# A two-block transformer on one core: the last embedding products moved behind the gate's, and two reorderings on VectorE

### What does this kernel compute?

```python
# first block, layer l
mod = (c_act @ w_ada[l] + b_ada[l])[:, None, :]
sh_m, sc_m, g_m, sh_f, sc_f, g_f = jnp.split(mod, 6, axis=-1)
h = x * (1.0 + sc_m) + sh_m
mix = token_mixers(h, w_in[l], w_out[l], ...)
x = layer_norm(DEEPNORM_ALPHA * x + (1.0 + g_m) * mix, ln_mix_g[l], ln_mix_b[l])
h = x * (1.0 + sc_f) + sh_f
...
# second block, end of layer l
x = x + rmsnorm(f, g_post_ffn[l])
e = p[l] @ w_ple_up[l]                       # 256 tokens, 256 -> 1024
g = jax.nn.sigmoid(rmsnorm(x, g_ple_gate[l]) @ w_ple_gate[l])
x = x + rmsnorm(e * g, g_ple_post[l])
```

### Which lines change?

In the last layer only one product of the embedding (tile 0, first half) stays ahead of the transposes of tile 0, and the second (tile 0, second half) lies between the transposes of both tiles. The two of tile 1 follow all products of the gate, and the last one is made in two pieces of 256 columns. The gate's results lie in banks 2 to 5. ScalarE takes the squares for the gate's norm behind the scaled copies of x, and the squares of tile 1 behind the second sigmoid and the load of its table. The last addition to x and its store go by halves of a row. At the head VectorE sums all four chunks before it copies the parameter columns and adds up the modulation's columns, and one rotation comes behind the modulated activations. In the layer norms the statistics of the first half are taken between the two residuals.

```diff
@@ TensorE, second block
+            def embedding(t, h, *places):
+                width = N // len(places)
+                for c, place in enumerate(places):
+                    ps = take(("e", t, h, c), V, place)
+                    for k in range(PLE // P):
+                        last = nc.tensor.matmul(ps[:, 0:width], pTT[:, k, t * P:(t + 1) * P], dslot(stage, "up")[:, k, h * N + c * width:h * N + (c + 1) * width],
+                                                start=k == 0, stop=k == PLE // P - 1)
+                    last.then_inc(tensor_done, T.step(("e", t, h, c)))
+            final = l == DEPTH - 1
+            if final:
+                embedding(0, 0, 0)
+                transposed_parts("xT3", x, 0, 4, stage, ("x", "ffn", 0))
+                embedding(0, 1, 1)
+                transposed_parts("xT3", x, 1, 6, stage, ("x", "ffn", 1))
+            else:
+                for t in range(TT):
+                    for h in range(2):
+                        embedding(t, h, 2 * t + h)
+                    transposed_parts("xT3", x, t, 4 + 2 * t, stage, ("x", "ffn", t))
             for t in range(TT):
                 for h in range(2):
-                    ps = take(("pg", t, h), A, 4 + 2 * t + h)
+                    ps = take(("pg", t, h), A, (2 if final else 4) + 2 * t + h)
...
+            if final:
+                embedding(1, 0, 6)
+                embedding(1, 1, 7, 0)
@@ VectorE, statistics of half a row
+        def half_moments(t, h):
+            nc.vector.bn_stats(st[:, 6 * h:6 * h + 6], x[:, t, h * N:(h + 1) * N]).then_inc(vector_done, V.step())
         def moments(name, t):
-            for h in range(2):
-                nc.vector.bn_stats(st[:, 6 * h:6 * h + 6], x[:, t, h * N:(h + 1) * N]).then_inc(vector_done, V.step())
@@ VectorE, head of the first block
                 rotation(0, 0)
-                ada_of(0)
-                ada_of(1)
+                for c in range(4):
+                    ada_of(c)
                 parameter_columns()
-                ada_of(2)
-                columns_of(0)
-                columns_of(1)
-                ada_of(3)
-                columns_of(2)
-                rotation(0, 1)
-                columns_of(3)
+                for c in range(4):
+                    columns_of(c)
                 for t in range(TT):
                     modulated("xT", "hT", t, mod[1], mod[0])
+                rotation(0, 1)
@@ VectorE, behind the mixers ("in" of layer 1 likewise)
                 if t:
                     modulated("xT2", "hT2", 0, scale, shift)
                     features_rest("hT2", 0, h_hi[0])
+                half_moments(t, 0)
                 dve.wait_ge(tensor_done, T.at(V, ("wo", t, 1)))
                 residual(bank(V, ("wo", t, 1)), t, 1, ("read", ("wo", t, 1)))
+                half_moments(t, 1)
                 moments("mix", t)
@@ VectorE, the last step
+            for c in range(pieces):
+                n = slice(c * width, (c + 1) * width)
+                stt(x[:, t, n], y[:, n], rstd[:, TT + t:TT + t + 1], x[:, t, n], ALU.mult, ALU.add).then_inc(vector_done, V.step(("x", name, t, c)))
...
+                for c in range(pieces):
+                    dve.wait_ge(tensor_done, T.at(V, ("e", t, h, c)))
+                    part = slice(h * N + c * width, h * N + (c + 1) * width)
+                    tt(y2[:, t, part], y2[:, t, part], bank(V, ("e", t, h, c))[:, 0:width], ALU.mult).then_inc(vector_done, V.step(("read", ("e", t, h, c))))
...
-            gated_embedding(1, 1)
+            gated_embedding(1, 1, 1 if following else 2)
             rms_var(("post", "ple"), 1)
-            rms_added("ple", 1, gb[:, :])
+            rms_added("ple", 1, gb[:, :], 1 if following else 2)
@@ ScalarE, second block
-                scale_squares("ple", t, o_cat[:, t, :])
+                if l + 1 < DEPTH:
+                    scale_squares("ple", t, o_cat[:, t, :])
                 parts_up("xT3", "hT3", t, g_ple, h_hi3)
+                if l + 1 == DEPTH:
+                    scale_squares("ple", t, o_cat[:, t, :])
...
             gated(1, 0)
-            squares(1, 0)
             if following:
+                squares(1, 0)
...
             gated(1, 1)
             table_of(ACT.Sqrt)
+            if not following:
+                squares(1, 0)
             squares(1, 1)
@@ SyncE, the store
+            for c in range(2):
+                n = slice(c * N, (c + 1) * N)
+                sp.wait_ge(vector_done, V.of(SECOND[-1], ("x", "ple", 1, c)))
+                sp.dma_start(token_major(out)[:, 1, n], x[:, 1, n]).then_inc(stored, 16)
```

More of the change, by code:

```diff
@@ L361, in rounded_before @@
             if name == "avcv":
-                return (FIRST[-1], T, ("gu1", NE - 1 if q else NE - 2)) if stage == SECOND[0] else (SECOND[0], T, ("e", 1, 1))
+                return (FIRST[-1], T, ("gu1", NE - 1 if q else NE - 2)) if stage == SECOND[0] else (SECOND[0], T, ("e", 1, 1, 0))
             if name == "aq":
@@ L1991, in rms_var, with rms_added @@
             ts(rstd[:, t:t + 1], total, 1.0 / D, RMS_EPS, ALU.mult, ALU.add).then_inc(vector_done, V.step((name, "var", t)))
-        def rms_added(name, t, y):
+        def rms_added(name, t, y, pieces=1):
             dve.wait_ge(scalar_done, A.at(V, (("post", name), "sqrt", t)))
@@ L1997, in rms_added @@
             dve.wait_ge(vector_done, V.now())
-            stt(x[:, t, :], y, rstd[:, TT + t:TT + t + 1], x[:, t, :], ALU.mult, ALU.add).then_inc(vector_done, V.step(("x", name, t)))
+            width = D // pieces
+            for c in range(pieces):
+                n = slice(c * width, (c + 1) * width)
+                stt(x[:, t, n], y[:, n], rstd[:, TT + t:TT + t + 1], x[:, t, n], ALU.mult, ALU.add).then_inc(vector_done, V.step(("x", name, t, c)))
+            V.also(("x", name, t))
             dve.wait_ge(vector_done, V.now())
@@ L2020, in joined, with both_moments @@
                 residual(psum[:, 4 + 2 * t + h, :], t, h, ("read", ("out", t, h)))
+            def both_moments(t):
+                for h in range(2):
+                    half_moments(t, h)
+                moments("in", t)
             def scaled(t):
@@ L2033, in dve_second @@
                     joined(0, h)
-                moments("in", 0)
+                both_moments(0)
                 scaled(0)
@@ L2038, in dve_second @@
                 parts_low("xT", "hT", 0, g_mix, h_hi[1])
-                moments("in", 1)
+                both_moments(1)
                 scaled(1)
@@ L2279, in dve_second @@
                 gained_and_added("ffn", 1, t, y2, lambda h: (psum[:, 4 + 2 * t + h, :], ("read", ("ffn", t, h))))
+            following = SECOND[l + 1] if l + 1 < DEPTH else None
             for t in range(TT):
@@ L2285, in dve_second @@
                 scale_done("ple", t)
-            following = SECOND[l + 1] if l + 1 < DEPTH else None
             if following:
@@ L2289, in dve_second, with gated_embedding @@
                     chunk_rest(following, "avcv", q)
-            def gated_embedding(t, h):
+            def gated_embedding(t, h, pieces=1):
                 dve.wait_ge(scalar_done, A.at(V, ("sig", t, h)))
-                n = slice(h * N, (h + 1) * N)
-                tt(y2[:, t, n], y2[:, t, n], bank(V, ("e", t, h)), ALU.mult).then_inc(vector_done, V.step(("eg", t, h)))
-                V.also(("read", ("e", t, h)))
+                n, width = slice(h * N, (h + 1) * N), N // pieces
+                for c in range(pieces):
+                    dve.wait_ge(tensor_done, T.at(V, ("e", t, h, c)))
+                    dve.sem_inc(waited)
+                    part = slice(h * N + c * width, h * N + (c + 1) * width)
+                    tt(y2[:, t, part], y2[:, t, part], bank(V, ("e", t, h, c))[:, 0:width], ALU.mult).then_inc(vector_done, V.step(("read", ("e", t, h, c))))
+                V.also(("eg", t, h))
                 dve.wait_ge(vector_done, V.now())
@@ L3041, in _ @@
                 sp_second(l)
[L3042 to L3045, removed]
+            sp.wait_ge(vector_done, V.of(SECOND[-1], ("x", "ple", 0)))
+            sp.dma_start(token_major(out)[:, 0, :], x[:, 0, :]).then_inc(stored, 16)
+            for c in range(2):
+                n = slice(c * N, (c + 1) * N)
+                sp.wait_ge(vector_done, V.of(SECOND[-1], ("x", "ple", 1, c)))
+                sp.dma_start(token_major(out)[:, 1, n], x[:, 1, n]).then_inc(stored, 16)
+            sp.wait_ge(stored, 16 * 3)
     return {"T": T.marks, "V": V.marks, "A": A.marks}
```

### What does the profiler show before the change?

The page is one execution under the profiler, slowest core; times in us unless marked ns, Lnnn a source line. Parts: engine busy times, 40 slices in busy tenths (PEclk is TensorE's granted clock), DMA queues, the critical chain, the costliest instruction groups (busy, mean ns, idle before and its releaser), DMA issues.

```text
span 1717.0 us, 19165 instructions
## 1 busy us (share of the span) xinstructions
PE 1649.6 (96%) x7463; PEld 1256.0 (73%) x7463; DVE 1082.3 (63%) x1684; ACT 717.0 (42%) x1105; POOL 0.2 (0%) x4
## 2 busy tenths in 40 slices
PE   6999999999999999999999989999999998999998
PEld 5465577888875655688888777878887877778885
DVE  8677587867655764884545566864546767655445
ACT  1133343434321333433434345753436755643445
POOL 0000000000000000000000000000000000000000
PEclk9998999999999999999999999799999997999999
DMA  9756356878654623556555752145556451444641
GB/s 355 287 197 221 122 184 243 296 260 288 228 210 159 245 91 105 184 196 224 169 201 167 243 158 74 50 148 187 181 192 224 143 185 49 148 147 150 218 164 45
DMA packets 218538, 314.98 MB, mean 183 GB/s; under 512 B 22468, under 2 KB 147788, under 8 KB 218320
## 3 DMA queue, kind: packets, MB, share of 16 engines
q1 hardware_dynamic: 217760, 313.63, 52.8%
q10 hardware_dynamic: 688, 0.13, 0.0%
HBM read 312.70 MB, written 1.05 MB: 183 GB/s over the span
## 4 chain that ended last, share of the span: by engine, by line
PE 85%; DVE 11%; ACT 2%; issue 1%; DMA 1%; SPq 0%; DVEq 0%; ACTq 0%
PE psum L592 18%; PE psum L593 18%; PE psum L594 18%; PE psum L528 10%; PE psum L1001 3%; DVE gring_parts L1315 2%; PE psum L1199 2%; DVE tmp L1318 2%; PE psum L599 2%; DVE arena L1318 2%; PE psum L645 1%; PE psum L548 1%; PE psum L549 1%; PE psum L550 1%; PE psum L568 1%; PE psum L569 1%
## 5 line engine op out<-in xcount | busy, mean ns | idle before, releaser
L594 PE MATMUL psum<-arena_parts,hT_parts 128*128 128x512 f32 x896 | 353.5, 394 | 0.0
L1315 DVE TENSOR_TENSOR gring_parts<-gring,arena_parts 128x2048 fp32r<-128x2048 f32 (+1 forms) x125 | 278.9, 2271 | 50.5 <-ACT arena_parts L2336 50.0
L2336 ACT ACTIVATE arena_parts<-gring 128x2048 fp32r<-128x2048 f32 (+1 forms) x125 | 231.5, 1905 | 0.4
L1315 DVE TENSOR_TENSOR arena_parts<-psum,ex_parts 128x256 fp32r<-128x256 f32 x106 | 44.6, 421 | 281.1 <-ACT ex_parts L2336 280.9
L528 PE MATMUL psum<-gring,hT 128*128 128x512 f32 (+1 forms) x448 | 199.0, 597 | 10.1 <-ACT arena L2336 3.4
L2336 ACT ACTIVATE ex_parts<-psum 128x256 fp32r<-128x256 f32 x106 | 40.5, 383 | 394.2 <-PE psum L645 394.2
L592 PE MATMUL psum<-arena_parts,o_cat_parts 128*128 128x512 f32 x512 | 204.2, 399 | 0.0
L593 PE MATMUL psum<-gring_parts,o_cat_parts 128*128 128x512 f32 x512 | 202.7, 396 | 0.0
L594 PEld LDWEIGHTS psum<-arena_parts,hT_parts 128*128 128x128 f32 x896 | 168.7, 188 | 39.7
L592 PE MATMUL psum<-arena_parts,ex_parts 128*128 128x512 f32 x424 | 177.3, 418 | 0.3 <-DVE arena_parts L1315 0.3
L593 PE MATMUL psum<-gring_parts,arena_parts 128*128 128x512 f32 x448 | 176.5, 394 | 0.0
(11 more groups left out here) (260 smaller groups left out, 2372.5 us busy)
## 6 DMA issues: line engine op xcount, KB each, us to landing
gring<-in_w_ffn_in SPq DMA_DIRECT2D x44, 1024.0 KB, 8.3
gring<-in_w_ada SPq DMA_DIRECT2D x20, 2048.0 KB, 9.7
gring<-in_w_in SPq DMA_DIRECT2D x16, 2048.0 KB, 12.5
gring<-in_w_gate SPq DMA_DIRECT2D x32, 1024.0 KB, 7.4
gring<-in_w_up SPq DMA_DIRECT2D x32, 1024.0 KB, 9.8
dring<-in_w_down SPq DMA_DIRECT2D x32, 1024.0 KB, 5.0
dring<-in_w_ffn_out SPq DMA_DIRECT2D x22, 1024.0 KB, 4.9
gring<-in_w_out SPq DMA_DIRECT2D x8, 2048.0 KB, 7.8
```

The source lines that it names most:

```text
L594: return nc.tensor.matmul(ps, lo, w, start=False, stop=stop)
L1315: return nc.vector.tensor_tensor(o, a, b, op)
L2336: return nc.scalar.activation(o, a, ACT.Copy)
```

### What were the times without the change?

| | before |
|---|---|
| median of three runs | 1717.24 us |
| profiled execution, its span | 1718.83 us, 1717.0 us |
| TensorE busy | 1649.6 us (96%) |
| VectorE busy | 1082.3 us (63%) |
| ScalarE busy | 717.0 us (42%) |
| chain of waits, by engine | TensorE 85%, VectorE 11%, ScalarE 2% |
| mean granted clock of TensorE | 0.975 |
| last store of x issued | 1714.01 us |

### What happened to the run time?

New time over old: 0.9965, so close to no change.

| | before | after |
|---|---|---|
| median | 1717.06 us (16 runs) | 1712.35 us (16 runs, 1704.29 to 1719.5) |
| ratio of the times | | 0.9965, 95% interval 0.9949 to 0.9981 |
| span of the profiled execution | 1717.0 us | 1712.3 us |
| mean granted clock of TensorE in it | 0.975 | 0.979 |
| last store of x issued | 1714.01 us | by 1710.2 us |

What follows compares the result with a forecast made beforehand. TensorE was taken to bound the kernel, with 85% of the chain of waits. Savings of 0.9 (head), 0.7 (mixers) and 1.5 us (end) summed to 3.1 us, so 1714.1 us, range 1710 to 1717.5 us.

Steps and rivals of the forecast that it cites:

- the head: Before the first input product: parameter copy and column sums fit under TensorE's 1.87 us of last-chunk sums; 0.9 us saved.
- the mixers: TensorE's 2.04 us wait behind each mixer: half the statistics move ahead of the second residual; 0.7 us saved in all.
- the end: Last layer's end: sigmoid and table load go under embedding products, 1.3 us saved; store by halves perhaps 0.2 us.
- Three quarters of the chance: Whole kernel: chance 0.76 of a time within 0.3%; faster by over 0.3% had 0.2, slower 0.04.
- the norm between the layers: Layer norm between the two layers: TensorE has no wait there, so moving the statistics gains nothing.
- The adverse case: Gate's products: TensorE arrives before VectorE finishes their weights, idles, runs at lower clock; about 1718 us; slower by over 0.3%: 0.04.

Runs made afterwards that it cites:

- second comparison: The changed kernel without further edits against the kernel before, new executions of both: 1714.13 us against 1717.03 us, ratio 0.9978.
- statistics alone: The kernel before with only the first half's statistics moved between the two residuals: 1714.91 us against 1716.81 us before, ratio 0.9988.
- end alone: The changed kernel with statistics and head as in the kernel before, so only the end is changed: 1715.88 us, ratio 0.9992.
- end and head: The changed kernel with both halves of the statistics back behind the second residual: 1714.17 us, ratio 0.9986 to the kernel before.
- the statistics put back: The same kernel as end and head, the changed kernel with both statistics halves behind the second residual again: 1714.17 us, ratio 0.9986.

### Why the time fell by more than forecast, step by step

The forecast was 1714.1 us, 3.1 us less: 0.9 us at the head, 0.7 us behind the mixers, 1.5 us at the end. Measured were 1712.35 us, 4.7 us less by the medians (by the ratio over all executions 0.35%, 3.3 to 8.8 us), and 2.9 us less in a second comparison (0.22%). Three quarters of the chance had been put on a change within 0.3%; the second comparison lies inside that and the first just outside.

**The main cause is that all three spots lay on TensorE's path: at the same granted clock the change is worth 3.4 us.** The segments of the two traces add up to 3.5 us: 1.06 us at the head up to the first input product, 0.82 us in two waits, 1.6 us at the end; with the 0.7 us that on average are left of the head, they are 3.1 us. The executions say the same once the clock is taken out. Their times follow the mean granted clock, so a straight line (least squares) was laid through the times of each kernel over this clock, and read at 0.980:

| kernel | executions | mean clock | time at 0.980 | less than before (95% interval) |
|---|---|---|---|---|
| before | 58 | 0.9788 | 1716.4 us | |
| statistics alone | 12 | 0.9804 | 1715.5 us | 0.9 us (0.4 to 1.5) |
| end alone | 10 | 0.9792 | 1714.9 us | 1.5 us (0.7 to 2.1) |
| end and head | 12 | 0.9797 | 1714.3 us | 2.1 us (1.5 to 2.6) |
| all three | 28 | 0.9808 | 1713.0 us | 3.4 us (2.7 to 4.1) |

The head was not changed alone; it stands in the difference of two rows, 0.6 us. The medians go the same way, but less clearly: with the end alone changed 1715.88 us, with the head as well 1714.17 us, with all three 1712.35 and 1714.13 us, before 1716.8 to 1717.1 us.

**Head, right up to the first input product; what is left behind it is less.** The step was that the copy of the parameter columns and the column sums fit under TensorE's sums of the last chunk, and that data arrive nearly as fast as they are used. TensorE's first input product starts 1.06 us sooner. In the five traces with this head it starts at 33.2 to 33.6 us, in the three with the old one at 34.4 to 34.5 us. VectorE waited only 0.17 us in front of the second half of either late chunk, so the arriving data were not a bound. What the forecast did not have is that TensorE's first products behind the head run at half speed (554 instead of 279 ns each), for two of them in one trace and for seven in another. At the next group of products the five traces with the new head are at 50.7 us on average (49.8 to 51.4), the three with the old one at 51.4 us (51.0 to 51.8), so that of 1.0 us some 0.7 us are left; in the first pair of traces, in which the end of the head came 1.06 us sooner, nothing was left.

**Mixers, direct part right, size of the whole too small.** The step was that half of the statistics moves into VectorE's wait of 0.31 us and 0.3 to 0.4 us for each layer is left. TensorE's waits went from 2.04 and 2.02 to 1.61 and 1.63 us, 0.8 us for both. At the norm between the layers TensorE does have a wait, against what was said, of 1.45 us for tile 0; it is 1.45 us before and after, so that this norm gains nothing is right. What the term left out is TensorE's clock. In the kernel before, it fell to 1.2 GHz behind both waits, which was to be seen in the trace: from the first transpose behind the wait to the first matmul of the experts' router it took 5.25 us. With the clock up it takes 4.32 us. In the pair of traces this is another 1.86 us, more than the waits themselves.

**Whether that is owed to the shorter wait is not settled.** Over eight traces of seven kernels, each with two waits behind mixers: behind 1.6 us the clock fell in 0 of 6 cases (changed kernel, its repetition, the statistics alone), behind 2.0 us in 3 of 6 (before, the statistics put back, the end alone), behind 2.36 us in 1 of 2, behind 0.15 us in 0 of 2. That would fit a shorter wait that keeps the clock up where the longer one loses it in about half of the cases; if so, the change saves an average of 0.9 us there beside the 0.8. So few cases don't exclude chance, and the length of the wait alone doesn't decide: in the same eight traces the clock fell in all 16 cases at an idle time of 1.87 us, in front of a small group of products of the second block, and in 9 of 16 at one of 2.25 to 2.27 us. Nor do the timings show it: the kernel whose waits were filled with matmuls took 1716.31 us, not less than the 1714.17 us of the one with the same waits empty; at the same clock of 0.980 the two are at 1714.6 and 1714.3 us, with an interval of 0.8 us less to 1.1 us more for the filled one. The Trainium skill says in "TensorE: Matmul & The Clock Gate", section "Part 1: The HAM clock gate", that the activity is looked at on a period which runs free of the kernel; the traces agree in that the same 2.04 us wait of one program had the fall in one layer and not in the other.

**End, right.** The step was that the sigmoid and its table load slip under the embedding products, 1.3 us, and the store by halves gives 0.2 us. The last squares come 1.2 us sooner, counted from the first embedding product, and the addition and the store take 0.4 us less. The six traces with the new end have 37.4 us for this stretch, the two with the old one 39.0 us. With the last piece of the store half as large, the time from the last addition to the end of the span fell only from 3.0 to 2.5 us.

**The adverse case did not come.** It was that TensorE reaches the gate's products before VectorE has prepared the second half of their weights. VectorE finished that at 1688.1 us and TensorE came to it at about 1688.7 us; between the last transposes and the last gate product no wait is in the trace.

**The rest goes with the clock, and whether the change brings that is open.** The sixteen executions of the changed kernel go from 1704.29 us at a mean granted clock of 0.987 to 1719.5 us at 0.974. Over the 28 of both comparisons the mean clock was 0.9808, over the 58 of the kernel before 0.9788 (difference 0.0004 to 0.0035). The mean times differ by 5.1 us: 3.4 us at the same clock, and 1.7 us by the higher one. If the change avoids the fall behind the mixers that came in half of the cases, it avoids on average one stretch of 3.4 us at half the clock. By estimate that raises the mean clock over 1717 us by 0.001, half of the difference of 0.002. The remainder may be luck, and so may all of it. That low stretches come and go without the edit is shown: a profiled execution with shorter waits took 1720.4 us, because the clock was low in a mixer that the edit doesn't touch (0.84 against 0.92 between 115 and 180 us).

### What carries over to other kernels?

- An edit that is worth a microsecond in 1.7 ms is read from segments between two fixed instructions, not from the span: the end took 37.4 us in each of six traces whose spans went from 1709.0 to 1716.5 us. The segment has to go on behind the spot, as the head shows, whose 1.06 us were gone 18 us later.
- When the times of executions follow the granted clock, compare them at the same clock: this gave 3.4 us in place of 4.7 and 2.9 us from the medians of two comparisons.
- When a wait of the bounding engine is priced, look at the instructions behind it too: if they run at half the clock, the price of the wait includes them, and shortening it may or may not give them back.
- Work of other engines that stands behind the last matmul (a sigmoid, a table load) can be covered by moving matmuls that depend on nothing late to the end of TensorE's program; TensorE's own end moved only from 31.0 to 31.3 us in that stretch.

### What did the runs show of the hardware that was not expected?

- TensorE's granted clock fell to 1.2 GHz behind the same idle time of 2.04 us in some cases and not in others, even in two layers of one execution; behind an idle time of 3.8 us, in front of the second block's first transposes, it fell within 5.3 us of the wait's start in all eight traces, and at one of 1.87 us, later in the second block, in all 16 cases.
- The first products behind the head took 554 ns each and later ones of the same shape 279 ns, while the granted clock in the profile's rows is 1.00 for both. Two to seven of them were slow, depending on the trace.
- A stretch of 3.4 us at half the clock behind a mixer cost 0.93 us and not 1.7 us. With the clock up, TensorE reaches the router sooner and waits 0.47 us there for VectorE. The Trainium skill, "TensorE: Matmul & The Clock Gate", section "Terms", has the penalty as the time at the lower clock times one minus the clock's share, which makes an estimate of 1.7 us here; the measured segment decides, and it shows why it is less.
- Executions of one program with the same work spread over 15 us, and their times follow the mean granted clock: 1704.29 and 1705.22 us at 0.987, 1719.5 us at 0.974.
